# Opening with all eight modulation columns on TensorE, and new places for the convolution's squares, sums and roots in block 1's heads

## The diff under test

In the opening all eight pairs of columns are made on TensorE. The two vectors c are now the weights (128x2) and the block of w_ada is the moving operand (128 columns); each pair gives two rows of 256, which ScalarE copies to SBUF and TensorE turns into columns with small transposes. The squares of x are added in pairs on VectorE; TensorE sums them to a 128x4 result (token on the partition), the root is taken on 128x4, and a diagonal matrix times ones spreads it back to 128x512 in PSUM. The order on TensorE (OPEN) interleaves the columns with the first four weight tiles of the feed-forward layer (gate 0, up 0, gate 1, up 1), which use each tile of h as it stands; their weights are loaded between the columns. The broadcast of c for VectorE and the later rows of w_adaT are loaded later. In block 1's heads each square of the convolution is taken soon after its channel tile is done and has a buffer of its own, the last square and the sum move ahead or stay, and both roots move from step 13 to step 15; the extra load of the root's table goes.

```diff
-ADA = [("pe", 0), ("dve", 5), ("pe", 1), ("dve", 6), ("dve", 7), ("pe", 2), ("pe", 3), ("pe", 4)]
+
+BEGIN = (0, "x", 1, 2, "w0", 3, "w1", 4, "w2", 5, "w3", 6, 7, "c")
+LOADS = []
+for _n in BEGIN:
+    if _n not in ("x", "c"):
+        LOADS += [("w", int(_n[1]))] if isinstance(_n, str) else [("ada", _n, 0), ("ada", _n, 1)]
+
+
+def half(j, which):
+    return ("ada", j, which)
+
+
+def around(j):
+    return [half(j, 0), ("column", j - 1), half(j, 1)]
+
+
+OPEN = [half(0, 0), half(0, 1), ("sum", 0), ("sum", 1), ("sum", 2), ("column", 0), ("sum", 3), half(1, 0), ("spread",), half(1, 1)]
+OPEN += around(2) + around(3) + [("f1", 0, (0, 1)), ("f1", 1, (0, 1))] + around(4)
+OPEN += [("f1", 2, (0, 1)), ("f1", 0, (2,)), ("f1", 1, (2,)), ("f1", 2, (2,))] + around(5)
+OPEN += [("f1", 3, (0, 1, 2)), ("f1", 0, (3,)), ("f1", 1, (3,)), ("f1", 2, (3,)), ("f1", 3, (3,))] + around(6)
+OPEN += [("f1", 4, range(4))] + around(7) + [("f1", 5, range(4)), ("column", 7), ("f1", 6, range(4)), ("f1", 7, range(4))]
+OPEN_DVE = [("made", 0), ("spread", 0), ("scaled", 0), ("lo", 0), ("low", 0), ("made", 1), ("scaled", 1), ("lo", 1), ("low", 1),
+            ("made", 2), ("scaled", 2), ("low", 2), ("lo", 2), ("made", 3), ("scaled", 3), ("low", 3), ("lo", 3)]
+for _n in range(4, 8):
+    OPEN_DVE += [("made", _n), ("scaled", _n), ("low", _n)]
...
-    norms = {9: [("conv", 3, p) for p in range(3)], 10: [("cn", 0)], 11: [("cn", 1)], 12: [("an", 0, 0)],
-             13: [("an", 0, 1), ("roots",)], 14: [("an", 0, 2), ("cn", 2, 0)], 15: [("cn", 2, 1), ("cn", 2, 2)],
-             16: [("cn", 2, 3)], 17: [("table",), ("cn", 2, 4)]}
+    norms = {4: [("csq", 0)], 7: [("csq", 1)], 9: [("conv", 3, p) for p in range(3)] + [("csq", 2), ("cn", 0)], 11: [("cn", 1)],
+             12: [("an", 0, 0)], 13: [("an", 0, 1)], 15: [("roots",)], 16: [("cn", 2, 0)], 17: [("cn", 2, 1), ("cn", 2, 2)],
+             18: [("cn", 2, 3)], 19: [("cn", 2, 4), ("an", 0, 2)]}
...
-            q.wait_ge(*ac.at("silu c"))
-            for who, j in ADA[0::1]:
-                if who != "pe":
-                    if j == 7:
-                        total(("rms", "x"), 512, "ones", sq(0, 2), po.at("sq", "x", 6), sq(2, 4), dv.at("sqlast", "x"))
-                    continue
-                o = bank("ada", j)
-                for which in range(2):
-                    r = 2 * ADA.index(("pe", j)) + which
+            banks.order(range(8))
+            for s in OPEN:
+                if s[0] == "ada":
+                    _, j, which = s
+                    o = bank("ada", j) if which == 0 else bank_of("ada", j)
+                    q.wait_ge(*ac.at("silu c"))
+                    r = LOADS.index(s)
                     q.wait_ge(*landed(r))
                     w = ring[:, r % NS, :].rearrange("p (k c) -> p k c", k=8)
                     for k in range(8):
-                        x = e.matmul(o[:, 2 * which:2 * which + 2], w[:, k, :], scv[:, k, :], start=k == 0, stop=k == 7)
+                        x = e.matmul(o[0:2, 128 * which:128 * which + 128], scv[:, k, :], w[:, k, :], start=k == 0, stop=k == 7)
                     x.then_inc(*mm.to("ada", j, which))
+                elif s[0] == "column":
+                    o = bank("column", s[1])
+                    q.wait_ge(*ac.at("ps", "ada", s[1]))
+                    for which in range(2):
+                        x = e.transpose(o[:, 2 * which:2 * which + 2], arow[:, s[1], 128 * which:128 * which + 128],
+                                        K("ident")[0:2, 0:2])
+                    x.then_inc(*mm.to("column", s[1]))
+                elif s[0] == "sum":
+                    p = s[1]
+                    o = bank("rms", "x") if p == 0 else bank_of("rms", "x")
+                    q.wait_ge(*dv.at("sq", "x", p))
+                    for t_ in range(4):
+                        x = e.matmul(o[:, t_:t_ + 1], S(2 * p)[:, 128 * t_:128 * t_ + 128], K("ones")[:, 0:1],
+                                     start=p == t_ == 0, stop=p == t_ == 3)
+                    if p == 3:
+                        x.then_inc(*mm.to("rms", "x"))
+                elif s[0] == "spread":
+                    o = psum[bank_index("spread")]
+                    banks.held.add(banks.of["spread",])
+                    q.wait_ge(*ac.at("diag x", 1))
+                    q.wait_ge(*dv.at("diag x", 3))
+                    for t_ in range(4):
+                        x = e.matmul(o[:, 128 * t_:128 * t_ + 128], K("ones"), S(8)[:, 128 * t_:128 * t_ + 128],
+                                     start=True, stop=True)
+                    x.then_inc(*mm.to("spread"))
+                else:
+                    _, k, ms = s
+                    for m in ms:
+                        w_ = ("gate", "up")[m % 2]
+                        if k == 0:
+                            banks.held.add(bank_index("f1", w_, m // 2))
+                        q.wait_ge(s_lo, m + 1)
+                        wh, wl = halves(m)
+                        q.wait_ge(*dv.at("f1", "h", k))
+                        x = three(bank_of("f1", w_, m // 2)[:, :], (wh[:, k, :], wl[:, k, :]), Hp(k, 0, 512), k == 0, k == 7)
+                        if k == 7:
+                            x.then_inc(*mm.to("w", m))
+                            mm.also("f1", w_, m // 2)
+            banks.held.clear()
...
-                    total(("rms", "c"), 256, "ones", sq(0, 1), po.at("sq", "c", 2), sq(1, 2), dv.at("sqlast", "c"))
+                    total(("rms", "c"), 256, "ones", sq(0, 1), po.at("sq", "c", 2), sq(3, 4), dv.at("sqlast", "c"))
...
+            e.activation(small[:, 4:5], K("ones")[:, 0:1], ACT.Sqrt).then_inc(*ac.to("table"))
+
+            def square_x(k):
+                q.wait_ge(s_x[k // 4], 16)
+                e.activation(S(k), XT[:, k, :], ACT.Square).then_inc(*ac.to("sq", "x", k))
+
+            def row_out(j):
+                q.wait_ge(*mm.at("ada", j, 1))
+                e.copy(arow[:, j, :], bank_of("ada", j)[0:2, 0:256]).then_inc(*ac.to("ps", "ada", j))
+
+            def column(k):
+                shifted("f1", k, k % 3, 2, M[:, k, :])
+
+            for k in range(7):
+                square_x(k)
+            row_out(0)
+            root(("x",), small[:, 0:4])
+            q.wait_ge(*ac.now())
+            for t_ in range(2):
+                e.activation(S(8)[:, 128 * t_:128 * t_ + 128], K("ident"), ACT.Copy, scale=small[:, t_:t_ + 1]).then_inc(
+                    *ac.to("diag x", t_))
+            hi(0)
+            column(0)
+            row_out(1)
+            hi(1)
+            column(1)
+            row_out(2)
+            column(2)
+            row_out(3)
+            hi(2)
+            column(3)
+            row_out(4)
+            hi(3)
+            column(4)
+            row_out(5)
+            column(5)
+            row_out(6)
             q.wait_ge(s_sb, 32)
             e.activation(AB[:, 0:2048], AB[:, 0:2048], ACT.Silu).then_inc(*ac.to("silu rows"))
-            for k in range(7):
-                q.wait_ge(s_x[k // 4], 16)
-                if k > 3:
-                    q.wait_ge(*po.at("sq", "x", k - 3))
-                e.activation(sq(0, 2) if k == 0 else F[:, k % 3, :], XT[:, k, :], ACT.Square).then_inc(*ac.to("sq", "x", k))
-            root(("x",), R(0, 2))
-            order = (5, 6, 7, 0, 1, 2, 3, 4)
-            for n in range(9):
-                if n == 7:
-                    hi(AHEAD - 1)
-                if n:
-                    j = order[n - 1]
-                    shifted("f1", j, (n - 1) % 3, 2, M[:, j, :])
...
-                elif s[0] == "cn" and s[1] == 0:
-                    for j in range(3):
-                        q.wait_ge(*dv.at("conv", j))
-                        if j > 1:
-                            q.wait_ge(*po.at("sq", "c", j - 1))
-                        e.activation(sq(0, 1) if j == 0 else sq(1, 2), cs[:, j, :], ACT.Square).then_inc(*ac.to("sq", "c", j))
+                elif s[0] == "csq":
+                    j = s[1]
+                    q.wait_ge(*dv.at("conv", j))
+                    e.activation(sq(j, j + 1), cs[:, j, :], ACT.Square).then_inc(*ac.to("sq", "c", j))
                 elif s[0] == "roots":
                     root(("c",), R(0, 1))
                     root(("a", 0), hs[:, 122:123])
-                elif s[0] == "table":
-                    e.activation(hs[:, 126:127], hs[:, 122:123], ACT.Sqrt).then_inc(*ac.to("table"))
...
-            ada_pair(5)
-            last_square("x", XT[:, 7, :], sq(2, 4), (s_x[1], 16))
-            ada_pair(6)
-            ada_pair(7)
-            recip(("x",), R(0, 2), 512, 1.0 / 1024)
-            order = (5, 6, 7, 0, 1, 2, 3, 4)
-            for n, j in enumerate(order):
-                if n == 7:
-                    lo(AHEAD - 1)
-                if j < 5:
-                    q.wait_ge(*mm.at("ada", j, 1))
-                    for which, ch in enumerate((1, 0)):
```

(171 more changed lines are left out.)

## The program it belongs to

```python
m  = silu(c)     @ w_ada + b_ada          # 9 rows of 1024; mc likewise from c_ctx
h  = rmsnorm(x, norm_ffn1) * (1 + m[1]) + m[0]      # ctx with mc
x  = x + 0.5 * m[2] * ((silu(gate) * up) @ w_ffn1_out)      # gate, up = split(h @ w_ffn1_in)
q, k, v, gb, gc, u = split_heads(modulate(rmsnorm(x, norm_mix), m[3], m[4]) @ w_mix_in)
a  = latent_attention(rope(q), rope(k), v, kc, vc)  # 8 heads, softmax over 512 keys
sc = gb * short_conv3(gc * u, conv_w)
mix = concat(rmsnorm(a), rmsnorm(sc))
x  = x + m[5] * (mix @ w_mix_out)
# then a second feed-forward layer, then block 2 (sparse attention, gating, 16 experts per head)
```

## Where the time went without the edit

| what | value |
|---|---|
| time, median of 3 runs | 1592.58 us (1592.13 to 1593.59) |
| profiled execution: its own time, and its span | 1591.74 us, 1590.0 us |
| TensorE busy | 1421.8 us (89%) |
| VectorE busy | 1129.3 us (71%) |
| ScalarE busy | 619.7 us (39%) |
| GpSimd busy | 411.2 us (26%) |
| chain that ended last, by engine | PE 61%, DVE 16%, DMA 15%, ACT 4% |
| first matmul of the first projection starts | 53.79 us |

### One profiled run, no edit

How to read it: one execution, slowest core, us unless ns; L and a number is a source line. 1 busy time by engine, 2 the same in 40 slices (tenths; PEclk the granted TensorE clock), 3 DMA queues, 4 the chain that set the end, 5 groups by cost and what they waited for, 6 DMA issues and landing times.

```text
span 1590.0 us, 19541 instructions
## 1 busy us (share of the span) xinstructions
PE 1421.8 (89%) x7157; PEld 1059.9 (67%) x7157; DVE 1129.3 (71%) x2289; ACT 619.7 (39%) x1347; POOL 411.2 (26%) x391
## 2 busy tenths in 40 slices
PE   6899999999999999999999998888888777777777
PEld 6788888889887899999899995333333333333322
DVE  5877675556875687777898779667777676677744
ACT  2422222223555644445556654333333333333322
POOL 2000010001200100011007225544455444444440
PEclk9799999999999999999999999999999999998999
DMA  9654586445642365565444679999999999999996
GB/s 371 223 164 143 154 283 211 153 148 156 225 135 79 93 192 183 177 179 177 154 139 151 199 303 394 421 422 421 421 422 421 421 422 420 421 421 422 422 421 283
DMA packets 86335, 435.94 MB, mean 274 GB/s; under 512 B 9504, under 2 KB 13728, under 8 KB 53216
## 3 DMA queue, kind: packets, MB, share of 16 engines
q0 software_dynamic: 45024, 298.08, 46.6%
q1 hardware_dynamic: 41216, 136.62, 26.4%
HBM read 433.61 MB, written 1.05 MB: 273 GB/s over the span
## 4 chain that ended last, share of the span: by engine, by line
PE 61%; DVE 16%; DMA 15%; ACT 4%; issue 1%; POOL 1%; SPq 0%; ACTq 0%; DVEq 0%; POOLq 0%
PE ps L546 15%; PE ps L548 15%; PE ps L547 15%; PE ps L927 13%; DMA HF<-in_puv,AB 8%; DMA WF<-in_puv,AB 4%; DMA work<-in_puv,AB 2%; DVE WR L1311 2%; DVE work L2134 1%; DMA ring<-in_w_adaT 1%; DVE HF L2134 1%; ACT L1286 1%; DVE ring L2134 1%; ACT WR L947 1%; ACT AB L1290 0%
## 5 line engine op out<-in xcount | busy, mean ns | idle before, releaser
L546 PE MATMUL ps<-HR,WR 128*128 128x256 f32 (+2 forms) x1224 | 389.3, 318 | 8.7 <-DVE WR L1311 7.1
L547 PE MATMUL ps<-HR,WR 128*128 128x256 f32 (+2 forms) x1224 | 384.9, 314 | 0.0
L548 PE MATMUL ps<-HR,WR 128*128 128x256 f32 (+2 forms) x1224 | 384.9, 314 | 0.0
L1311 DVE TENSOR_TENSOR WR<-ring,WR 128x1024 fp32r<-128x1024 f32 (+1 forms) x245 | 285.5, 1173 | 119.8 <-ACT WR L947 118.7
L947 ACT CAST WR<-ring 128x1024 fp32r<-128x1024 f32 (+1 forms) x245 | 241.7, 993 | 299.3 <-PE ps L548 299.1
L546 PEld LDWEIGHTS ps<-HR,WR 128*128 128x128 f32 x1224 | 234.4, 191 | 25.5 <-issue 6.8
L547 PEld LDWEIGHTS ps<-HR,WR 128*128 128x128 f32 x1224 | 234.4, 192 | 14.1 <-issue 0.2
L548 PEld LDWEIGHTS ps<-HR,WR 128*128 128x128 f32 x1224 | 234.2, 191 | 14.1
L546 PE MATMUL ps<-AR,WR 128*128 128x256 f32 (+1 forms) x535 | 165.4, 309 | 0.9 <-DVE AF L1704 0.9
L547 PE MATMUL ps<-AR,WR 128*128 128x256 f32 (+1 forms) x535 | 164.9, 308 | 0.0
L548 PE MATMUL ps<-AR,WR 128*128 128x256 f32 (+1 forms) x535 | 164.9, 308 | 0.0
(11 more groups left out here) (325 smaller groups left out, 2272.2 us busy)
## 6 DMA issues: line engine op xcount, KB each, us to landing
AB<-in_w_adaT POOLq DMA_DIRECT2D x56, 512.0 KB, 4.4
ring<-in_f1i SPq DMA_DIRECT2D x44, 512.0 KB, 4.4
ring<-in_f2i SPq DMA_DIRECT2D x44, 512.0 KB, 3.5
ring<-in_w SPq DMA_DIRECT2D x29, 512.0 KB, 3.6
ring<-in_f1o SPq DMA_DIRECT2D x21, 512.0 KB, 3.7
ring<-in_f2o SPq DMA_DIRECT2D x16, 512.0 KB, 3.9
ring<-in_wq SPq DMA_DIRECT2D x16, 512.0 KB, 4.3
ring<-in_mi SPq DMA_DIRECT2D x12, 512.0 KB, 4.3
```

Source lines behind the costliest of these rows:

```text
L546: e.matmul(o, l[0], r[0], start=first, stop=False)
L547: e.matmul(o, l[0], r[1], start=False, stop=False)
L548: return e.matmul(o, l[1], r[0], start=False, stop=last)
L1311: e.tensor_tensor(WS[:, m % NSP, 1, 0:nk * cols], ring[:, (NA + m) % NS, 0:nk * cols], WS[:, m % NSP, 0, 0:nk * cols].bitcast(F32), ALU.su ...
```

## Timing with the edit

Change in run time: -0.48%.

The kernel after takes 1584.76 us, the median of 6 runs (1579.23 to 1585.03), against 1592.36 us before in the same comparison (6 runs, 1589.27 to 1593.59): 7.6 us less, a ratio of 0.9952 with a 95% interval of 0.9939 to 0.9964. It is faster, by a little over half of what was forecast. The profiled execution took 1584.82 us, its span is 1583.0 us, and that of before was 1590.0 us.

What follows compares the result with a forecast made beforehand. The prediction took the opening to be bound by getting h ready, with TensorE's own work setting its end after the change. Opening 8 us plus heads 5 us made 13 us, to 1579.5 us, with 8 in 10 for 1569 to 1591 us.

Steps and rivals of the forecast that it cites:

- 8 us from the opening: Opening: the first four weight tiles end at about 69 us against 77, 8 us gained.
- 5 us from the heads: Block 1's heads: spread squares give back perhaps 3 us, later roots about 2 us.
- the step that failed: End of the opening: all of the 8 us gained there was taken to lie on the path.
- 69 us instead of 77 us: Opening: columns 28 us, 96 matmuls 20.5, sums, spread and transposes about 5, start near 7, allowance 8.
- 0.214 us: First four weight tiles: time per matmul, read from 28 matmuls in 6 us.
- 0.11 us forecast: Opening's columns: one pass over 128 moving columns at full clock, from four 128-column transposes in 0.44 us.
- The forecast of 0.22 us: Opening's columns: one pass over 128 moving columns at the low clock, from 32 passes in 6.99 us.
- The way to the other side: Opening: two-column weights keep the clock low, opening ends near 100 us, about 1610 us in all; slower given 0.12.
- 3 us from squares and sum: Heads: squares at 505.2 us hold up softmax items until 513.0 us; spreading them gives back perhaps 3 us.
- 2 us from the later roots: Heads: a 1.28 us table load, and one more back, stands before the last softmax items; later roots give about 2 us.

## Review

### Why the prediction was right in its direction and too large

The forecast was 13 us, to 1579.5 us: 8 us from the opening and 5 us from the heads. Measured were 7.6 us (9.2 us in a second comparison of the same two kernels). Direction and range held; the sum was too large by 5.4 us, and the step that failed is the one that counted all that the opening wins as kept. The opening's first four weight tiles end 7.6 us earlier (8 us forecast), but where they hand over to the fifth tile, TensorE waits for that tile's low part; with the wait and, in one execution, a fall of the clock after it, 2.9 to 5.8 us are given back. The gain that is left comes from the rest of the opening's lead and from the new places in the heads, which alone bring 3.7 us.

**What the opening wins.** The forecast had TensorE finish the first four weight tiles at 69 us instead of 77 us. The trace has 70.76 us instead of 78.38 us, 7.6 us earlier against 8 us forecast. Both ends came late in part because the matmuls of a tile stand 0.227 us apart (24 in 5.44 us) and not 0.214 us: the forecast had divided 6 us by a count of 28 that takes in matmuls lying only partly in that stretch. In the difference this nearly cancels. A pass over 128 columns took 0.115 us at full clock (16 in 1.84 us; 0.11 us forecast) and 0.22 us at the low one (16 in 3.50 us). The forecast of 0.22 us was read from passes of another shape, with two moving columns; that it came out is in part luck. The way to the other side, that weights of only two columns would leave the clock low through the opening, did not come about: the granted clock was low for a time (0.53 from 16 to 22 us) and 1.00 from 22 to 66 us.

**What it gives back, which the forecast left out.** It ended its sum at the fourth tile and did not ask how the fifth gets ready. Each tile of weights is split into a high part (ScalarE) and a low part (VectorE), and there are four buffers for split weights. With the columns interleaved, the first four tiles all end within the last few microseconds, so the fifth tile's high part starts only at 68.96 us; VectorE's order then puts two modulation rows (4.6 us) ahead of the low part. TensorE waited 2.64 us. In the profiled execution the clock fell after that wait, and the fifth tile took matmuls 0.43 us apart for 6 us; it ended 11.3 us after the fourth, where a tile takes 5.44 us (from 78.38 to 83.82 us before). That gives back 5.8 us, of which about 2.8 us are the wait and about 3.0 us the clock, and leaves 1.8 us. In another execution of the same kernel the wait was 2.60 us, the clock stayed, and 2.9 us were given back. With the low parts made ahead of the modulation rows the wait was 0.39 us, the fifth tile ended 6.2 us after the fourth, 0.7 us were given back, and the kernel took 1580.84 us, 10.7 us less than before. The interval of its ratio (0.9915 to 0.995) overlaps those of the kernel after (0.9939 to 0.9964, and 0.9928 to 0.9956), so that the traces and not the times show what the order is worth. So the handover is the largest part of the missing gain that the runs show, and one line of order on VectorE decides most of it.

**What the opening is worth as it stands.** With the opening changed and the heads as before the kernel took 1586.09 us, 5.5 us less than before (ratio 0.9969, 0.9956 to 0.9981). I had expected 1.8 us from a single trace in which the clock had fallen. In the trace of this run the clock stayed and the end of the feed-forward layer comes 3.5 us earlier; the other 2 us lie behind it, in stretches that were not changed. With only the heads changed the kernel took 1587.85 us, 3.7 us less (ratio 0.9977, 0.9967 to 0.9987). The two sum to 9.2 us, and the two together gave 7.6 us; the intervals of about 2 us either way leave room for that difference. The measured gain thus comes from both parts; which of them gives more is not shown, as their intervals overlap.

**The heads.** Forecast were 5 us: 3 us from squares and sum, 2 us from the later roots. The size is near what one trace shows (4.7 us from the first scores to the first output) and above what the change of the heads alone gave (3.7 us, 2.1 to 5.3 us by its interval). The split was wrong. With only the two roots moved later and the extra table load left out, in the kernel before, the time was 1591.95 us (ratio 1.0004, 0.9994 to 1.0014): no difference. The last softmax items start 2.7 us earlier, but the table load of 1.28 us, the root and the products of the convolution then stand behind them instead of ahead. What pays is the rest of the new places, which the run with all of the heads' changes has and the run with the roots alone lacks: each square is taken when its channel tile is done, in a buffer of its own, and the sum no longer waits for three squares and two additions in turn. The gap between the two pairs of items around it went from 9.96 us (503.08 to 513.04 us) to 4.65 us (500.59 to 505.24 us). About 3.2 us of that were the squares and additions (504.74 to 507.90 us on the chain before). Another part was clock: the sum's four passes on the chain took 2.09 us before and 0.94 us after; between 500 and 510 us the granted clock was 0.80 before and 1.00 after, where TensorE was busy for 6.65 of the 10 us before and for 9.82 after. How much the roots add on top of the squares was not tried.

**What is not from the change.** Ahead of the heads the profiled execution of before ran 12 matmuls at the low clock (0.21 us apart), that of after did not; this is 1.5 us of the 7.0 us between the two spans. The run with only the heads changed, which is the kernel before up to that place, is 1.6 us earlier there, so it is chance in one execution and not a gain. And between the first output and the end about 1 us was lost (8.0 us ahead, then 7.0 us). This stretch took 1053.8 us in the trace of before and 1054.8 us in that of after, but 1054.2 us in the second execution of the kernel after, and 1053.3 to 1054.9 us over all eight traces, so it too is within what executions differ by.

### What to carry to other kernels

When work is pulled forward into an opening, the sum has to run on to the first steady step behind it: ask which buffers all come free at once, and what stands ahead of the next preparation in each engine's order. Move a helper engine's background work behind the preparation that TensorE waits for next; here one such line shortened the handover to the fifth tile to 6.2 us, from 8.4 us where the clock stayed and 11.3 us where it fell. The times point the same way (10.7 us less than before with it, 7.6 and 9.2 us without), but their intervals overlap. Before a stretch of one trace is taken as the kernel's way, look at a second execution of it: a wait of the same length cost 3 us of clock in one and none in the other.

### What the hardware showed that was not expected

Two fp32 forms that load TensorE for about the same time went together with different clocks. In the kernel before, with blocks of 128x128 as weights and two moving columns, the clock fell while TensorE was busy all the time: 27 passes took 3.53 us from 30.67 us on, 0.13 us each, then 57 took the 12 us from 36 to 48 us, 0.21 us each, at a granted clock of 0.50. (In the kernel before with only the heads changed the record reads 1.00 over that stretch with the same 57 passes, so there the spacing is the better witness.) In the kernel after, with weights of two columns and 128 moving columns, the clock rose while TensorE was busy: 16 passes took 3.50 us from 17.70 us on, 0.22 us each, at a granted clock of 0.50 from 16.3 to 19.3 us; from 22.51 us on the passes took 0.115 us, and the clock was 1.00 from 22 to 66 us. No run changed the form alone, so that the form is the cause is not shown. The rows, two of before and one of after (in the first, the clock stands third from the end):

```profile
36.00:48.00 12.00, 12.00 (x57) 11.95 (x56) 11.02 (x28) 5.17 (x11) 0.00 (x0) 0.50 0.98 385
```

```profile
30.67 3.53 PE L586 MATMUL ps<-sc,ring 128*128 128x2 f32 x27
```

```profile
17.70 3.57 PE L622 MATMUL ps<-ring,sc 128*2 128x128 f32 x16
```

After a wait of 2.64 us the clock fell in one execution (0.57 from 72 to 78 us); after one of 2.60 us in another execution of the same kernel it stayed (1.00). The Trainium skill, "TensorE: Matmul & The Clock Gate", section "What's actually happening", says that the low clock is the default state and that activity releases it, and calls the count of slow matmuls run-variable. At this place the traces agree: after the fall 14 matmuls ran before the spacing went from 0.43 back to 0.23 us, and in the other execution none did at the low clock. From 36 to 48 us of the kernel before, work without a pause did not bring the clock back. With extra matmuls in the wait, the four runs lay within 0.6 us of each other, against 5.3 us for the six runs of the unchanged kernel beside them; with so few runs that the fall makes the difference is not shown.
